# HGRN2 state increments as 32-row products in four PSUM banks, in-block scores in two halves

## The edit

The block-diagonal copies are gone. The increment of block j of a tile is a product of 32 rows, rows 32j to 32j+31 of `Kt` and of the values, and goes to bank j of four banks (the two of `score_pair`, and two of the former ring). The four prompt tiles are done in one go, and use the four 128-column places of each bank; the sample's tile follows once VectorE has finished the prompt's. In-block scores have a bank of their own and are computed in two 64-token halves of each tile. The states of a head are kept in 16 places instead of a ring of 12. The sample's scores move behind the first `mem_kv`.

```diff
-        Vbd = area(OZ, NT, 4, P)
+        zeros = area(OZ, 2304)
-        Sring = area(OZ + 3840, 12, P)
+        states = area(OZ, 16, P)
...
+        inc_banks = [pair[:, 0, :], pair[:, 1, :], banks[4], banks[5]]
+        pt_bank = banks[3]
...
             def hgrn(h):
                 pe.wait_ge(hg_ready, h + 1)
-                b = V.open(pe)
+                if h:
+                    pe.wait_ge(pt_read, 2 * h)
+                else:
+                    pe.wait_ge(v_free, V.filled)
                 for t in range(4):
-                    s = slice(t * P, (t + 1) * P)
-                    ins = mm(b[:, t * P:(t + 1) * P], kHat[h][:, s], qHat[h][:, s], start=True, stop=True)
-                V.close(ins)
-                b = V.open(pe)
-                ins = mm(b[0:DEC, 0:DEC], kHat[h][:, SEQ:TOK], qHat[h][:, SEQ:TOK], start=True, stop=True)
-                mark["PT", h] = V.close(ins)
+                    for i in range(2):
+                        s = slice(t * P + 64 * i, t * P + 64 * (i + 1))
+                        ins = mm(pt_bank[64 * i:64 * (i + 1), s], kHat[h][:, s], qHat[h][:, s], start=True, stop=True)
+                ins.then_inc(pt_full, 1)
...
                 mem_kv(2 * h)
...
+                pe.wait_ge(pt_read, 2 * h + 1)
+                mm(pt_bank[0:DEC, 0:DEC], kHat[h][:, SEQ:TOK], qHat[h][:, SEQ:TOK], start=True, stop=True).then_inc(pt_full, 1)
+
+                def increments(tiles):
+
+                    for t in tiles:
+                        c = t % 4
+                        for j in range(TILES[t][1] // BLK):
+                            r = slice(BLK * j, BLK * (j + 1))
+                            ins = mm(inc_banks[j][:, c * P:(c + 1) * P], Kt[r, t, :], hiN[r, t, h * P:(h + 1) * P],
+                                     start=True, stop=True)
+                    ins.then_inc(inc_full, 1)
...
-                increments(0)
-                increments(1)
+                increments(range(4))
                 mem_kv(2 * h + 1)
-                outputs(0)
-                for t in range(1, NT):
-                    if t + 1 < NT:
-                        increments(t + 1)
+                for t in range(3):
                     outputs(t)
+                pe.wait_ge(state_ready, NT * h + 4)
+                increments([SAMPLE])
+                outputs(3)
+                outputs(SAMPLE)
...
-            def spread_v(h):
...
-                    ins = g.tensor_copy(Vbd[s, 0:nt, j, :], hiN[s, 0:nt, h * P:(h + 1) * P])
```

More of the change, by code:

```diff
@@ L394, in encoder @@
         f_gate, f_sums, q_gate, hg_ready = (sem(f"hgrn_{n}") for n in ("f_gate", "log_sums", "q_gate", "heads_ready"))
-        vbd_ready = sem("v_blocks_ready")
+        pt_full, pt_read = sem("hgrn_scores_full"), sem("hgrn_scores_masked")
+        inc_full, state_ready = sem("state_increments_full"), sem("states_of_a_tile_ready")
         eg_ready, sg_ready = sem("exp_gate_ready"), sem("swish_gate_ready")
@@ L662, in outputs @@
                     if t == 0:
-                        pe.wait_ge(v_free, mark["PT", h])
-                    pe.wait_ge(v_free, state_at[t])
+                        pe.wait_ge(pt_read, 2 * h + 2)
+                    pe.wait_ge(state_ready, NT * h + t + 1)
                     if t == SAMPLE:
@@ L673, in outputs @@
                             continue
-                        s0 = St0[:, h, :] if t == SAMPLE and j == 0 else Sring[:, (h * NBLK + g) % 12, :]
+                        s0 = St0[:, h, :] if t == SAMPLE and j == 0 else states[:, min(g - 1, 15), :]
                         ins = mm(b[BLK * j:BLK * (j + 1), 0:P], hqT[:, h, t0 + BLK * j:t0 + BLK * (j + 1)], s0,
@@ L677, in outputs @@
                     mark["O", h, t] = A.close(ins)
-                increments(0)
-                increments(1)
+                pe.wait_ge(a_free, mark["Kt", h])
+                if h == 0:
+                    pe.wait_ge(a_free, mark["proj", 5, SAMPLE])
+                    pe.wait_ge(s_free, NT * H)
+                increments(range(4))
                 mem_kv(2 * h + 1)
-                outputs(0)
-                for t in range(1, NT):
-                    if t + 1 < NT:
-                        increments(t + 1)
+                for t in range(3):
                     outputs(t)
+                pe.wait_ge(state_ready, NT * h + 4)
+                increments([SAMPLE])
+                outputs(3)
+                outputs(SAMPLE)
             for h in range(H):
@@ L714, in _ @@
             pe.wait_ge(a_free, mark["mixT"])
+            pe.wait_ge(state_ready, NT * H)
             for t in range(NT):
@@ L1071, in _ @@
             for c in range(4):
-                sp.dma_start(y_flat[:, 2304 * c:2304 * (c + 1)], area(OZ, 2304)).then_inc(y_zero, 16)
+                sp.dma_start(y_flat[:, 2304 * c:2304 * (c + 1)], zeros).then_inc(y_zero, 16)
             for u in range(2, 6):
@@ L1102, in _ @@
             sp.dma_start(x_sb[0:DEC, SAMPLE, :], a["x_sample"][0]).then_inc(ldxr, 16)
-            sp.wait_ge(v_free, mark["G", H - 1, SAMPLE])
+            sp.wait_ge(state_ready, NT * H)
             sp.dma_start(ns_p[0, 0].rearrange("h d v -> d h v"), SF[:, 0:H, :]).then_inc(sts, 16)
@@ L1242, in _ @@
             n.step(g.memset(PT, 0.0))
-            n.step(g.memset(Vbd, 0.0))
+            n.step(g.memset(zeros, 0.0))
             n.settle()
@@ L1274, in _ @@
                 if t == NT - 3:
-                    spread_v(0)
                     po.wait_ge(ssq_ready, NT + 2)
@@ L1292, in gated_head @@
                 po.wait_ge(mix_ready, NT + h + 1)
-            for h in range(1, H):
-                spread_v(h)
             for h in range(H):
@@ L1845, in hgrn_main @@
             def hgrn_main(h):
[L1846 to L1855, removed]
+                ve.wait_ge(pt_full, 2 * h + 1)
+                v.copy_predicated(PT[:, 0:4, :], bdmask.unsqueeze(1).broadcast_to([P, 4, P]),
+                                  pt_bank.rearrange("p (t c) -> p t c", t=4)).then_inc(pt_read, 1)
+                ve.wait_ge(pt_full, 2 * h + 2)
+                v.copy_predicated(PT[0:DEC, SAMPLE, 0:DEC], bdmask[0:DEC, 0:DEC], pt_bank[0:DEC, 0:DEC]).then_inc(pt_read, 1)
                 def update(t):
-                    b = V.take(ve)
                     last = TILES[t][1] // BLK - 1
@@ L1861, in update @@
                         g = 4 * t + j
-                        inc = b[:, j * P:(j + 1) * P]
-                        dst = SF[:, h, :] if g == SEQ // BLK - 1 else SF[:, H + h, :] if g == NBLK - 1 else state(g + 1)
+                        inc = inc_banks[j][:, (t % 4) * P:(t % 4 + 1) * P]
+                        dst = SF[:, h, :] if g == SEQ // BLK - 1 else SF[:, H + h, :] if g == NBLK - 1 else states[:, min(g, 15), :]
+                        old = St0[:, h, :] if g == SEQ // BLK else states[:, max(min(g - 1, 15), 0), :]
                         if g == 0:
@@ L1868, in update @@
                                 ve.wait_ge(ldcache, 48)
-                            ins = stt(out=dst, in0=state(g), scalar=EB[:, h, g:g + 1], in1=inc, op0=ALU.mult, op1=ALU.add)
+                            ins = stt(out=dst, in0=old, scalar=EB[:, h, g:g + 1], in1=inc, op0=ALU.mult, op1=ALU.add)
                         if j < last:
                             n.link(ins)
[L1872 to L1876, removed]
+                    ins.then_inc(state_ready, 1)
+                    ve.wait_ge(state_ready, NT * h + t + 1)
+                if h == 0:
+                    ve.wait_ge(y_zero, 64)
+                ve.wait_ge(inc_full, 2 * h + 1)
+                for t in range(4):
                     update(t)
+                ve.wait_ge(inc_full, 2 * h + 2)
+                update(SAMPLE)
             for h in range(H):
```

## What the kernel has to compute

```
# per head, per block of 32 tokens (keys and queries already carry their decays)
out   = mask(q k^T) v + q S          # scores within the block, and the state before it
S     = decay * S + K^T v            # K: 32 x 128, v: 32 x 128, S: 128 x 128
```

## Baseline

| what | before |
|---|---|
| time, median of 3 (lowest to highest) | 1148.36 us (1147.75 to 1148.55) |
| span of the profiled execution | 1144.7 us |
| busy: TensorE, VectorE, ScalarE, GpSimd | 92%, 40%, 16%, 10% |
| four heads in the chain of waits | 276.13 to 374.18 us |
| TensorE, VectorE busy from 276 to 310 us | 33.67, 17.56 us of 34.00 |
| TensorE, VectorE busy from 310 to 336 us | 24.34, 17.97 us of 26.00 |
| one head's scores of four tiles (L634), in the chain | 1.09 us |
| outputs of one tile (L668 and L675), in the chain | 0.22 and 0.35 us |
| one state update (L1869), in the chain | 0.36 us |
| from 450 to 630 us: TensorE busy, DMA share | 178.11 us of 180.00, 0.33 |
| from 630 to 1144 us: TensorE busy, DMA share | 434.57 us of 514.00, 0.99 |

### Its profile

One profiled execution on the slowest core, in us unless ns is written; L12 is line 12 of the kernel. 1 busy time (PEld: TensorE's weight loads), 2 busy tenths in 40 slices (PEclk: granted clock), 3 DMA queues, 4 the chain that ended last, 5 costly groups with the idle time before them and its releaser, 6 DMA issues.

```text
span 1144.7 us, 11623 instructions
## 1 busy us (share of the span) xinstructions
PE 1049.2 (92%) x4578; PEld 546.0 (48%) x4578; DVE 463.5 (40%) x780; ACT 186.8 (16%) x487; POOL 112.9 (10%) x169
## 2 busy tenths in 40 slices
PE   6999999999999999999999999997877789987885
PEld 3577744555444546777657433332332233333331
DVE  3259734573665025003325764332323233332235
ACT  0147133433112300112201010000000000000001
POOL 1200001132105101000000110000000000000002
PEclk9999999999999999999999899998999899999999
DMA  8611140222230733113055899999999999999997
GB/s 258 239 57 39 53 152 1 81 109 83 74 111 30 255 147 117 56 50 147 1 216 230 306 395 421 429 425 427 427 426 427 430 424 427 426 426 426 424 410 257
DMA packets 56983, 281.50 MB, mean 246 GB/s; under 512 B 13333, under 2 KB 15253, under 8 KB 44130
## 3 DMA queue, kind: packets, MB, share of 16 engines
q1 hardware_dynamic: 44882, 262.57, 57.2%
q10 hardware_dynamic: 7152, 8.96, 2.2%
q0 software_dynamic: 4896, 9.23, 2.2%
HBM read 272.82 MB, written 22.81 MB: 258 GB/s over the span
## 4 chain that ended last, share of the span: by engine, by line
PE 70%; DMA 17%; DVE 5%; SPq 5%; issue 2%; ACT 0%; DVEq 0%; POOL 0%; ACTq 0%; POOLq 0%
PE banks L517 23%; DMA arena<-in_exp_w_down_dram 14%; PE banks L505 14%; PE banks L915 10%; PE banks L905 6%; SPq L1159 4%; PE banks L521 3%; DMA arena<-expert_rows 2%; PE banks L767 2%; PE score_pair L741 2%; PE banks L655 1%; DVE arena L1769 1%; PE score_pair L571 1%; PE banks L872 1%; PE banks L605 1%
## 5 line engine op out<-in xcount | busy, mean ns | idle before, releaser
L517 PE MATMUL banks<-arena 128*128 128x512 f32 x640 | 285.6, 600 | 2.5 <-DMA arena<-in_w_in_dram 1.8
L915 PE MATMUL banks<-arena 128*64 128x512 f32 x1024 | 236.1, 617 | 36.9 <-issue 34.8
L517 PEld LDWEIGHTS banks<-arena 128*128 128x128 f32 x640 | 120.0, 192 | 147.2 <-issue 145.7
L915 PEld LDWEIGHTS banks<-arena 128*64 128x64 f32 x1024 | 83.2, 142 | 186.1 <-issue 184.8
L505 PE MATMUL banks<-arena 128*128 128x288 f32 x640 | 156.1, 406 | 0.0
L905 PE MATMUL banks<-arena 128*64 128x512 f32 x512 | 116.4, 608 | 23.8 <-DMA arena<-in_exp_w_down_dram 15.9
L505 PEld LDWEIGHTS banks<-arena 128*128 128x128 f32 x640 | 121.4, 190 | 33.8 <-issue 0.4
L1384 ACT ACTIVATE arena<-banks 128x512 f32<-128x512 f32 (+6 forms) x135 | 61.6, 492 | 377.3 <-PE banks L517 111.0
L905 PEld LDWEIGHTS banks<-arena 128*64 128x64 f32 x512 | 38.2, 140 | 90.8 <-issue 76.3
L1607 ACT ACTIVATE arena<-banks,arena 128x512 f32<-128x512 f32 x17 | 11.7, 687 | 411.4 <-PE banks L915 387.7
L2159 DVE SCALAR_TENSOR_TENSOR arena<-banks,arena 128x512 f32<-128x512 f32 x34 | 25.4, 750 | 102.8 <-PE banks L905 95.2
(11 more groups left out here) (320 smaller groups left out, 965.1 us busy)
## 6 DMA issues: line engine op xcount, KB each, us to landing
arena<-in_exp_w_gate_dram SPq DMA_DIRECT2D x30, 2048.0 KB, 32.3
arena<-in_exp_w_up_dram SPq DMA_DIRECT2D x29, 2048.0 KB, 32.9
arena<-in_exp_w_down_dram SPq DMA_DIRECT2D x28, 2048.0 KB, 35.3
arena<-in_w_in_dram SPq DMA_DIRECT2D x7, 2048.0 KB, 8.5
arena<-in_exp_w_down_dram SPq DMA_DIRECT2D x16, 512.0 KB, 11.1
expert_rows<-arena SPq DMA_DIRECT2D x4, 1152.0 KB, 8.0
out_dram<-arena SPq DMA_DIRECT2D x4, 1024.0 KB, 10.5
arena<-in_w_mem_k_dram SPq DMA_DIRECT2D x2, 2048.0 KB, 9.7
```

The lines of the kernel that those rows point to most:

```text
L517: ins = mm(b[:, :], x, w[:, k, :], start=k == 0, stop=k == KC - 1)
L915: ins = mm(bank[own, :], xgT[:, k, own], w[j][:, k, :], start=k == 0, stop=k == KC - 1)
```

## Timing with the edit

New time over old: 0.9934, so faster.

| | before | changed |
|---|---|---|
| median of 6 (lowest to highest) | 1147.86 us (1146.42 to 1148.55) | 1139.52 us (1136.99 to 1144.58) |
| ratio, 95% interval | | 0.9934 (0.9920 to 0.9948) |
| span of the profiled execution | 1144.7 us | 1138.7 us |
| the four heads, in the chain of waits | 276.13 to 374.18: 98.05 us | 275.91 to 365.15: 89.24 us |

The changed kernel is faster, by 8.3 us between the medians. Two lines of its page: busy time and instructions of the engines, and the granted clock of TensorE in 40 slices, in tenths.

A forecast was written before the change was run, and what follows sets the result against it. From 276 to 374 us TensorE and VectorE were taken to bound the kernel in turns. Savings of 2.4 + 5.2 + 3.0 + 0.4 = 11 us gave a forecast of 1137 us, between 1134 and 1142.

The forecast's parts named there:

- Heads 0 and 1: From increments to increments in heads 0 and 1: 23.0 us against 25.4 before, VectorE still bounding; 2.4 us in the sum.
- the forecast wait of TensorE: In heads 0 and 1, where VectorE still bounds the time, TensorE waits some 2.5 us.
- How well neighbours overlap: 32-row increment products on four row groups overlap in part: 1.8 us for sixteen, 0.4 for the sample's four instructions.
- The way to slower: 32-row products run one by one, weight loads uncovered: 72 cost 47 us instead of 9, about 1175 us; slower given 0.04.
- Outputs: Three tiles' output products, a term of the sum for heads 0 and 1: 1.7 us.
- about 20.5: After two steps of 23.0 us, about 20.5 on TensorE alone, against 48.7 from 310.42 to 359.14: 5.2 us less.
- Last head and scores: The last head takes 12.0 us instead of 15.0; the halved scores give 0.4 us at the start.
- Behind the heads the gain is kept.: After the heads TensorE is full until 630 us; expert weights start by buffers it frees, so the 11 us stay.
- Weights of the output projection: The first w_out weights may come up to 1 us late, as their load starts with the last mem_kv.
- GpSimd's copies: GpSimd's copies of the values were hidden, so removing them gives nothing.

## Looking back

### Why the prediction held, and where it missed

**The main cause.** The kernel became faster because the increments became short enough to be moved as a whole ahead of the second memory product (`mem_kv`), under which VectorE then does all the prompt updates of the head. In the runs made, only the two together gave the full gain. By the four heads in the chain of waits:

| | long block-diagonal products | short 32-row products |
|---|---|---|
| increments in two lots, around the second memory product | 98.05 us (the kernel before) | 99.69; 95.89 with TensorE's waits filled with products that nobody reads, at the full clock |
| prompt increments all ahead of it | 101.06; about 98.0 without the falls of the clock | 89.24 and 87.67 (the changed kernel, two profiles) |

With the short products in two lots the kernel took 1149.1 us, with the long products in the new order 1149.7, where the kernel before took 1147.5 beside them; both together took 1139.5 (and 1138.1 in a second session). The short products cut sixteen increments from 3.63 us to 1.10. In two lots, half of the state updates, and the sample's, stay behind the second memory product, where all that follows waits for them: 2 us a head in the run with the waits filled. Some 0.7 us of these 2 belong to that run's order and not to the split, as the sample's increments waited there for the last prompt update. Without that wait, which was not run, short products in two lots would take some 93 us at the full clock (an estimate: 95.89 less 0.7 for each head), about half of the gain. In the new order all sixteen updates run under the memory product (7.06 us), but long products put their 3.63 us ahead of everything in that head.

One wait is left. In head 0 of the changed kernel VectorE has done the last prompt update at 291.6 us and then waits 3.53 us for the sample's increments, which stand behind the second memory product and the outputs of three tiles (2.12 us). Whether they can go ahead of those outputs was not run.

**Heads 0 and 1, forecast to be bound by VectorE at 23.0 us from increments to increments.** Measured 23.03 and 23.04, and the forecast wait of TensorE, some 2.5 us, was 2.16. That the sum held so closely is partly luck, as its terms erred both ways: sixteen increments took 1.10 us where 1.8 was estimated, the outputs of three tiles 2.12 where 1.7 was, and the second memory product 7.06 where 6.87 was.

**How well neighbours overlap.** The estimate of 1.8 us for sixteen products came from two 64-row products that overlap only in part. Four row groups did much better: in the timeline, eight instructions, which are four products, follow the eight before them after about 0.22 us, and all sixteen took 1.10. Full products of 128 rows and 128 columns took 0.27 us each (1.09 for the four of the scores before), so that 0.07 us for each of the sixteen is about a quarter of that. The Trainium skill, "TensorE: Matmul & The Clock Gate", Part 3, describes this: products in different 32-row groups of the array run concurrently, and four of 512 columns measured 3.07 times as fast. The trace agrees that they run side by side, here with 128 columns; no run here has 32-row products one by one.

**The way to slower.** It was feared that 32-row products run one by one with their weight loads uncovered, at some 0.65 us each, for 1175 us in all. That did not come: they took 0.07 us each.

**Outputs.** Three of them were priced at 0.57 us each from the kernel before; from the second tile on they take 0.42 and 0.36 us when they follow each other directly. The first part, the 128-column product, took 0.22 us in the chain before, when long increments stood between the outputs. This term of the sum was too small by 0.4 us a head.

**Head 2, forecast at "about 20.5" us on TensorE alone.** This step missed a cost. It took 22.37 us in the first profile and 20.81 in the second. The difference is the clock: behind the 2.16 us wait for the mask, the increments and the start of the memory product ran at the lower level (granted 0.57 from 330 to 334 us) in one execution and at the full level in the other. The prediction had counted that wait, but only as idle time.

**Last head and scores.** 12.0 us was forecast for the last head; it took 12.36. The start of head 0 became 0.47 us shorter, 0.4 forecast; with full scores put back 0.33 us of that was lost, and the whole (1141.7 us) could not be told from the changed kernel.

**"Behind the heads the gain is kept."** Only in part, in the profiles. At the first product of the memory queries, at 441.88 us, the changed kernel is 9.04 us ahead. At the router, twelve instructions (six products) took 2.61 us in place of 1.43, the clock granted from 624 to 630 us being 0.50 (0.77 and 0.66 in the same stretch before), and the lead fell to 7.9. At the end the last load of expert rows took 22.34 us in place of 20.72, and the two products (four instructions) behind it 3.66 in place of 1.92, so that 6.0 was left between the two profiled executions. A second execution of the changed kernel lost in the same places (1.98 and 3.33 us for these two groups of products). But the run that only filled the waits in heads 1 and 2, with the same code behind the heads, took 1.43 us at the router and kept 8.6 us of a lead of 9.99. So these losses are no fixed part of the change, and what sets them is open.

By the medians the whole gain was 8.3 us, and 10.0 in the second session. The forecast of 1137 us, with 1134 to 1142 around it, thus held partly by luck: 11 us were summed for the heads, 8.8 and 10.4 came in the two profiles, and neither the losses behind the heads nor the clock's part in head 2 were in the sum.

**Weights of the output projection, forecast to come up to 1 us late.** Not in the changed kernel: the projection's first product waits 0.60 us for ScalarE's drain, not for weights. In the run with full scores, one product of 128 columns for each tile, it did wait 1.60 us for them, so the margin is thin.

**GpSimd's copies.** They were said to be hidden. No copy of the values is in the chain of the kernel before, nor in that of the run with long products in the new order, which makes them again. That they were free is read from the chains; no run changed them alone.

### What to carry to other kernels

A shorter product pays where it lets the order change: price it together with what may then move, and test either half alone before crediting one of them, with nothing else moved beside it. Where a chain alternates between two engines, look for work that the second can do under something long of the first, and move all of its inputs ahead of that. When a change turns work into waiting on TensorE, count the wait twice: as idle time, and as a chance that what follows runs at the lower clock.

### What the runs showed of the hardware

- One program, two executions, the same waits of 2.16 us: in one the granted clock fell to 0.57 over the following 4 us and cost 1.57 us, in the other it stayed at 1.00. With short products in two lots TensorE waited more often (eight waits of up to 0.9 us and one of 2.2), and falls cost at least 3.8 us of 99.69. With the waits filled with products that nobody reads the clock stayed at 1.00 and the heads took 95.89 us. That is one profile each, so that filling prevents a fall is not shown.
- A memory product behind 32-row increments takes 7.06 us where it took 6.87 behind the long ones, in the kernel before and also in the new order (all read in the chain, at the full clock). The Trainium skill, "TensorEngine Tiling (Array Packing)", Key Properties, says that changing the tiling mode drains TensorE. The 0.19 us fit that, but no run isolates them.
- A weight load of 32 rows and 128 columns takes 181 to 187 ns, about that of 128 rows (186 to 192 in the scores before). Sixteen products with two loads each, some 5.9 us of loads by that, yet fit into 1.10 us: loads of different row groups overlap.
